# Sample values on column groups, masks of group A added by VectorE, and a last norm over two columns

**Trace summary.** How to read it: one execution, slowest core, us unless ns; L and a number is a source line. 1 busy time by engine, 2 the same in 40 slices (tenths; PEclk the granted TensorE clock), 3 DMA queues, 4 the chain that set the end, 5 groups by cost and what they waited for, 6 DMA issues and landing times.

```text
span 420.5 us, 8191 instructions; the slowest of 8 cores (417.5 to 420.5 us)
## 1 busy us (share of the span) xinstructions
PE 406.7 (97%) x3425; PEld 384.8 (91%) x3425; DVE 164.9 (39%) x348; ACT 128.8 (31%) x281; POOL 53.6 (13%) x75
## 2 busy tenths in 40 slices
PE   9899999999999999999999999999999999999992
PEld 8799989897999899889987889999999999999991
DVE  2557375463663394676234453621111100000035
ACT  2656453734432163343124443231111100000022
POOL 0003371120042000110273000000000000000032
PEclk9999999999999999999999999999999999999998
DMA  6997778550005310004410399888888838787501
GB/s 167 282 279 258 210 189 265 131 154 0 16 2 209 106 51 2 16 1 151 120 63 14 113 284 364 274 271 259 268 280 261 273 124 286 230 284 293 206 2 57
DMA packets 25941, 71.61 MB, mean 170 GB/s; under 512 B 3664, under 2 KB 9912, under 8 KB 25904
## 3 DMA queue, kind: packets, MB, share of 16 engines
q1 hardware_dynamic: 22544, 64.57, 47.4%
q0 software_dynamic: 2976, 6.22, 5.6%
q10 hardware_dynamic: 384, 0.29, 0.2%
HBM read 69.43 MB, written 3.32 MB: 173 GB/s over the span
## 4 chain that ended last, share of the span: by engine, by line
PE 86%; DVE 6%; DMA 3%; ACT 3%; issue 0%; SPq 0%; DVEq 0%; ACTq 0%
PE scores L1674 34%; PE projected L1133 11%; PE projected L1135 10%; PE projected L1134 10%; DMA keys_turned<-x_turned 3%; PE projected L1190 3%; PE turned L1315 3%; PE projected L1333 3%; PE projected L1369 2%; PE scores L1695 2%; PE scores L1291 2%; DVE work L1006 1%; PE scores L1282 1%; PE projected L1357 1%; DVE w_keys_lo L900 1%; PE projected L1344 1%
## 5 line engine op out<-in xcount | busy, mean ns | idle before, releaser
L1133 PE MATMUL projected<-w_values_hi,x_hi 128*128 128x256 f32 (+5 forms) x240 | 68.1, 285 | 1.8 <-DVE x_lo L840 1.6
L1135 PE MATMUL projected<-w_values_hi,x_lo 128*128 128x256 f32 (+5 forms) x240 | 66.6, 279 | 0.0
L1134 PE MATMUL projected<-w_values_lo,x_hi 128*128 128x256 f32 (+5 forms) x240 | 66.5, 278 | 0.0
L1674 PE MATMUL scores<-h_times_gain,weight_ring 128*128 128x144 f32 x512 | 63.0, 286 | 0.0
L1674 PE MATMUL scores<-hidden,weight_ring 128*128 128x144 f32 x512 | 62.9, 286 | 0.0
L1674 PEld LDWEIGHTS scores<-h_times_gain,weight_ring 128*128 128x128 f32 x512 | 62.9, 190 | 0.0
L1674 PEld LDWEIGHTS scores<-hidden,weight_ring 128*128 128x128 f32 x512 | 62.8, 190 | 0.0
L1133 PE MATMUL projected<-x_hi,w_keys_hi 128*128 128x260 f32 x192 | 55.5, 289 | 0.5 <-DVE queries_turned L917 0.5
L1135 PE MATMUL projected<-x_hi,w_keys_lo 128*128 128x260 f32 x192 | 54.1, 282 | 0.0
L1134 PE MATMUL projected<-x_lo,w_keys_hi 128*128 128x260 f32 x192 | 54.1, 282 | 0.0
L1133 PEld LDWEIGHTS projected<-w_values_hi,x_hi 128*128 128x128 f32 (+1 forms) x240 | 42.2, 176 | 4.4 <-DVE x_lo L840 2.1
(11 more groups left out here) (250 smaller groups left out, 578.2 us busy)
## 6 DMA issues: line engine op xcount, KB each, us to landing
weight_ring<-w_up SPq DMA_DIRECT2D x32, 512.0 KB, 4.8
weight_ring<-w_down SPq DMA_DIRECT2D x32, 512.0 KB, 5.8
weight_ring<-w_v SPq DMA_DIRECT2D x8, 512.0 KB, 5.7
work<-x_rows SPq DMA_DIRECT2D x8, 512.0 KB, 8.3
weight_ring<-w_q SPq DMA_DIRECT2D x8, 512.0 KB, 6.3
weight_ring<-w_out SPq DMA_DIRECT2D x8, 512.0 KB, 10.9
weight_ring<-w_ple_gate SPq DMA_DIRECT2D x8, 512.0 KB, 6.5
weight_ring<-w_k SPq DMA_DIRECT2D x6, 512.0 KB, 9.8
```

What stands on the lines that cost most here:

```text
L1133: nc.tensor.matmul(out, ah, bh, start=first, stop=False)
L1134: nc.tensor.matmul(out, ah, bl, start=False, stop=False)
L1135: return nc.tensor.matmul(out, al, bh, start=False, stop=last)
L1674: last = nc.tensor.matmul(product_bank(step), w[:, (k % KD) * P:(k % KD) * P + P], operand[:, k, :], start=k == 0, stop=k == blocks - 1)
```

**Old kernel.**

| what | value |
|---|---|
| time, median of 3 (lowest to highest) | 421.23 us (420.76 to 421.73) |
| the profiled execution's own time, its span | 422.3 us, 420.5 us (slowest core) |
| TensorE (PE) busy | 406.7 us, 97% |
| VectorE (DVE), ScalarE (ACT), GpSimd (POOL) busy | 164.9, 128.8, 53.6 us |
| granted clock of TensorE, by core | 0.993 to 0.995 |

**Task.**

```python
def _rmsnorm(x, g):
    y = x * lax.rsqrt(jnp.mean(x * x, axis=-1, keepdims=True) + RMS_EPS)
    return y * g

def _stick_breaking(q, k, v, q_pos, k_pos):              # group A
    z = jnp.einsum('bqhd,bkhd->bhqk', q, k) * scale
    mask = k_pos[None, :] < q_pos[:, None]
    log_keep = jnp.where(mask, -jax.nn.softplus(z), 0.0)
    after = lax.cumsum(log_keep, axis=3, reverse=True) - log_keep
    w = jnp.where(mask, jnp.exp(jax.nn.log_sigmoid(z) + after), 0.0)
    return jnp.einsum('bhqk,bkhd->bqhd', w, v)

# per layer, for the prompt and for the samples
xn = _rmsnorm(h, g_attn)
aq, ak, av, bq, bk, bv, cq, ck, cv, dq, dk, dv, df = split(xn @ w_in)
o = concat(attention A, B, C, D)
h = h + o @ w_out
h = h + jnp.square(jax.nn.relu(_rmsnorm(h, g_mlp) @ w_up)) @ w_down
h = h + jax.nn.sigmoid(h @ w_ple_gate) * (p_l @ w_ple_proj)
y = _rmsnorm(h, g_final)
```

**Modification.** The sample rows of values (tile 8) are projected from the weights as they lie in the ring, in plain float32: eight blocks of 128 features go to four column groups of 32, two to each, which leaves four partial sums on the partitions. ScalarE copies them to SBUF, and a matmul with a row picker adds them (step VS); tile 8 moves to the front of its group, and the ring tiles are held until it is done. For the prompt heads of A, VectorE adds the mask as it moves the scores to SBUF, in place of two matmuls per head, and ScalarE and VectorE then work on that copy; the second head of a pair is two steps later in the list instead of one. In the last norm the sums of squares come out as columns of two, the root and the reciprocal work on these, and TensorE turns the result back to rows. The order of loads of x rows, of key chunks in A and of embeddings shifts with this.

```diff
-                out.append((t + (y - u if g == "A" else 0), 1, ("X", g, y)))
+                out.append((t + (2 * (y - u) if g == "A" else 0), 1, ("X", g, y)))
...
+            if name == "w_v":
+                eng.wait_ge(p_full, PROJ["V", GROUPS[at // 2], 8] + 1)
...
+        v = [v[8], v[0], v[1], ("VS", g), ("W", "k", g, 0)] + v[2:8]
...
+                def sample_parts(step):
+                    g, out = step[1], bank(step)
+                    bank_free(step)
+                    pe.wait_ge(x_own, 1)
+                    pe.wait_ge(wf_in, 16)
+                    at = P if g == "B" else 0
+                    for k in range(KD):
+                        t = TILES.index(("w_v", 2 * GROUPS.index(g) + k // 4, True))
+                        pe.wait_ge(w_in[t % RING], 16 * (t // RING + 1))
+                        rows, x = slice(32 * (k % 4), 32 * (k % 4) + 32), xown[:, k, OWN - 32:]
+                        first = k % 4 * 2 * P
+                        last = nc.tensor.matmul(out[rows, at:2 * P], x, ring[:, t % RING, first + at:first + 2 * P], start=k < 4, stop=k >= 4, skip_group_check=True)
+                        if g == "D":
+                            last = nc.tensor.matmul(out[rows, 2 * P:2 * P + 4], x, wf[:, k, :], start=False, stop=k >= 4, skip_group_check=True)
+                    last.then_inc(p_full, 1)
+
+                def sum_sample_parts(step):
+                    g = step[1]
+                    bank_free(step)
+                    pe.wait_ge(rounded, 1)
+                    evacuated(pe, ("V", g, 8))
+                    w = slice(P if g == "B" else 0, 2 * P + (4 if g == "D" else 0))
+                    nc.tensor.matmul(bank(step)[0:DEC_S, w], vpick[:, :], vpart[:, w], start=True, stop=True).then_inc(p_full, 1)
...
+                    if t == 8 and step != sample_values(g):
+                        w = slice(P if g == "B" else 0, 2 * P + (4 if g == "D" else 0))
+                        nc.scalar.copy(vpart[:, w], bank(step)[:, w]).then_inc(read_sem(step), 1)
+                        return
...
+                    if g == "A" and u < SAMPLE:
+                        scores_full(dve, g, u)
+                        if u == 0:
+                            dve.wait_ge(mask_in, 64)
+                        if u >= 2:
+                            dve.wait_ge(weights["A"], u - 1)
+                        nc.vector.tensor_tensor(second(g, u), scores_of(g, u), key_masks[:, :], ALU.add).then_inc(score_read_sem(g, u), 1)
...
-                        nc.scalar.activation(b, scores_of(g, u), ACT.Abs).then_inc(a_abs, 1)
+                        nc.scalar.activation(b, second(g, u) if u < SAMPLE else scores_of(g, u), ACT.Abs).then_inc(a_abs, 1)
...
-                            nc.tensor.matmul(out[:, halves_of[0]], ident_r[:, :], slots[:, :], start=False, stop=True, skip_group_check=True)
-                            last = nc.tensor.matmul(out[:, halves_of[1]], ident_r[:, :], mask[:, :], start=False, stop=True, skip_group_check=True)
...
-                    own_rstd(1)
+                    dve.wait_ge(res_root, 2)
+                    nc.vector.reciprocal(r[:, 1, 0:2], r[:, 1, 0:2]).then_inc(res_rstd, 1)
+                    dve.wait_ge(res_turned, 1)
...
+                    def sum_last_total():
+                        pe.wait_ge(res_total[1], KD - 2)
+                        for n, at in enumerate((0, DEC_S)):
+                            nc.tensor.matmul(NS[1][:, n:n + 1], total[:, at:at + P], ones[:, 0:1], start=n == 0, stop=False, skip_group_check=True)
+                        pe.wait_ge(last_sq, 2)
+                        for n, at in enumerate((0, DEC_S)):
+                            last = nc.tensor.matmul(NS[1][:, n:n + 1], sq[:, KD - 1, at:at + P], ones[:, 0:1], start=False, stop=True, skip_group_check=True)
+                        last.then_inc(res_sum[1], 1)
+
+                    def turn_last_rstd():
+                        pe.wait_ge(res_rstd, 2)
+                        for out in (NS[0], PB[0]):
+                            nc.tensor.matmul(out[:, 0:P], r[:, 1, 0:1].broadcast_to((P, P)), ident, start=True, stop=True)
+                            nc.tensor.matmul(out[:, P:OWN], r[:, 1, 1:2].broadcast_to((P, P)), ident[:, P - DEC_S:], start=True, stop=True, skip_group_check=True).then_inc(res_turned, 1)
```

More of the change, by code:

```diff
@@ L117, in value_tiles, with sample_values, last_values @@
     return (6, 7, 8) if g == "B" else range(9)
+def sample_values(g):
+    return ("VS", g)
+def last_values(g):
+    return ("V", g, 7)
 def key_blocks(g):
@@ L155, in attention_steps @@
         for y in heads_in_scores(g, u):
-            out.append((t + (y - u if g == "A" else 0), 1, ("X", g, y)))
-            late = (y - u) * (1 if g == "A" else 0.1)
+            out.append((t + (2 * (y - u) if g == "A" else 0), 1, ("X", g, y)))
+            late = (y - u) * (2 if g == "A" else 0.1)
             out.append((t + (1 if g == "A" else 0.5) + late, 2, ("X2", g, y)))
@@ L193, in project @@
             out += v_out(4) + [("XS", 3, 0), ("XS", 3, 1)] + v_out(5) + [k[0][2], ("SQ", 0), ("SQ", 2), ("SQ", 1)]
-            out += [v[6], ("SR", 1), ("E", 6), ("SQ", 3), v[7], ("SR", 3), ("E", 7), ("SQ", 4), ("SQ", 5), v[8], ("E", 8), ("SQ", 6), ("SQ", 7)]
-            out += [k[0][3], ("W", "k", g, 1), ("SQ", 8), q[0], ("SR", 5), q[1], ("SR", 7), ("R",), k[1][0], ("W", "v", nxt, 0), ("RT",), ("AS", 0)]
-            out += [k[1][1], ("AS", 1), ("W", "v", nxt, 1), k[1][2], ("LV",), k[1][3]]
-            return out
-        elif g != "B":
-            v = v[:2] + [("W", "k", g, 0)] + v[2:]
+            out += [v[6], ("SR", 1), ("E", 6), ("SQ", 3), v[8], ("E", 8), v[7], ("SR", 3), ("E", 7), ("SQ", 4), ("SQ", 5), ("VS", g), ("E", 9), ("SQ", 6), ("SQ", 7)]
+            out += [k[0][3], ("W", "k", g, 1), ("SQ", 8), q[0], ("SR", 5), q[1], ("SR", 7), ("R",), k[1][0], ("W", "v", nxt, 0), k[1][1], ("RT",), ("AS", 0)]
+            out += [k[1][2], ("AS", 1), ("W", "v", nxt, 1), k[1][3], ("LV",)]
+            return out
+        if g == "B":
+            return [v[0], v[2], v[1]] + k[0] + [("VS", g)] + q
+        v = [v[8], v[0], v[1], ("VS", g), ("W", "k", g, 0)] + v[2:8]
         out = v + k[0][:1]
-        out += [("G",), k[0][1], ("F",)] + k[0][2:] if g == "D" else k[0][1:]
+        out += [("G",)] + k[0][1:3] + [("F",)] + k[0][3:] if g == "D" else k[0][1:]
         if g == "B":
@@ L207, in project @@
         return out + ([("FT",)] if g == "D" else [])
-    a = attention_steps("A", {0: 0, 2: 6, 4: 11}, {0: 4, 1: 5, 2: 10, 3: 11, 4: 15}, {0: 6, 2: 12, 4: 16})
+    a = attention_steps("A", {0: 0, 2: 6, 4: 11}, {0: 4, 1: 6, 2: 10, 3: 12, 4: 15}, {0: 7, 2: 14, 4: 16})
     c = difference_steps()
     d = attention_steps("D", {0: 1, 2: 3, 4: 5}, {0: 2.5, 1: 2.5, 2: 4.5, 3: 4.5, 4: 7}, {0: 4, 2: 6, 4: 8})
-    b = attention_steps("B", {0: 8, 2: 10, 4: 12}, {0: 11.5, 1: 11.5, 2: 14, 3: 14, 4: 16}, {0: 15.5, 2: 15.5, 4: 18})
+    b = attention_steps("B", {0: 8, 2: 10, 4: 12}, {0: 11.5, 1: 11.5, 2: 14, 3: 14, 4: 16}, {0: 15.5, 2: 15.5, 4: 17})
     def merge(items, steps, out):
@@ L220, in merge @@
                 out.append(item)
-                if item[0] not in ("V", "K", "Q", "PLE", "HALF"):
+                if items and items[0] == ("VS", "B"):
+                    out.append(items.pop(0))
+                if item[0] not in ("V", "K", "Q", "PLE", "HALF") or item in (("V", "B", 8), ("PLE", 0), ("PLE", 1)):
                     continue
@@ L232, in schedule @@
     norm = [(0, 7, ("CN",)), (1, 7, ("HN",))]
-    others = [("PLE", n) for n in range(3)] + [s for n in range(5) for s in (("HALF", n), ("PLE", n + 3))] + [("HALF", n) for n in range(5, KD)]
+    others = [("PLE", n) for n in range(6)] + [("HALF", 0), ("PLE", 6), ("HALF", 1), ("PLE", 7)] + [("HALF", n) for n in range(2, KD)]
     merge(project("B") + others, norm + d + b, out)
@@ L249, in encoder @@
         SCHED = schedule()
-        PROJ = numbered(s for s in SCHED if s[0] in ("V", "K", "Q", "TAB", "F", "FT", "O", "PLE", "HALF", "HN"))
+        PROJ = numbered(s for s in SCHED if s[0] in ("V", "VS", "K", "Q", "TAB", "F", "FT", "O", "PLE", "HALF", "HN"))
         SPLITS = numbered(s for s in SCHED if s[0] == "W")
@@ L364, in encoder @@
             rstd = sb("x_rstd", [P, TOK], until=early)
+            vpart, vpick = sb("sample_values_in_four_parts", [P, 2 * P + 4], until=early), sb("sample_row_picker", [P, DEC_S], until=early)
             xsum, rcol = sb("x_squares_sums", [P, 9], until=early), sb("x_rstd_columns", [P, 9], until=early)
@@ L389, in encoder @@
             weights = {g: sem(f"weights_ready_{g}") for g in GROUPS}
-            a_abs, a_exp, a_ln, a_sp, a_sum = (sem("stick_" + n) for n in ("abs", "exp", "ln", "softplus", "summed"))
+            a_abs, a_exp, a_ln, a_sp, a_sum, a_left = (sem("stick_" + n) for n in ("abs", "exp", "ln", "softplus", "summed", "subtracted"))
```

(98 more changed lines are left out.)

2 lines of the change are left out of this document (1 added, 1 removed).

**Outcome.** The edit cost 1.3% of the run time.

| what | before | after |
|---|---|---|
| time, median | 421.0 us | 426.98 us |
| ratio, 95% interval | | 1.0134 (1.0118 to 1.0150) |
| span of the profiled execution, all cores | 417.5 to 420.5 us | 422.0 to 426.0 us |
| mean granted clock of TensorE, by core | 0.993 to 0.995 | 0.982 to 0.988 |

The change made the kernel slower on every core. Executions in which some cores ran at a lower clock are in no ratio: here one of 440.14 us, which does count in the median beside 425.99, 426.18 and 427.77 us, and in the last experiment three of 441.32 to 443.64 us.

What follows compares the result with a forecast made beforehand. TensorE, busy 97% of the span, was taken as the bound. Sample values 4.0 us, masks 2.2 and tail 0.8 made 7.0 us, less perhaps 0.3 of new waits: 414.5 us, between 411.5 and 418.0.

Steps and rivals of the forecast that it cites:

- mask adds given to VectorE: Masks of A: VectorE gets four adds of 1,024 columns instead of mask matmuls, while TensorE has projections to run.
- column groups that run one after another: Sample values: eight matmuls and sum take 3.9 us against 2.78; with weight-split delays 424 us; chance of slower 0.05.
- VectorE's adds as a danger: Part of the 424 us case: VectorE's adds delay the weight splits by some 1 us in each of two stages.
- Sample values: Projection of 16 sample rows on column groups: gain 1.2 us each for A and C, 4.0 us over all groups.
- Masks: Prompt heads of A: mask matmuls leave TensorE, 1.1 us per pair of heads, 2.2 us for two pairs.
- New waits: TensorE: perhaps 0.3 us lost where weight tiles are held in the ring for longer.
- Tail: Last norm after the last product: shorter reciprocal, one addition fewer, some returned by turning back on TensorE; gain 0.8 us.

Runs made afterwards that it cites:

- the last experiment: Against the changed kernel, group C alone projects its sample values as the kernel before does, without a summing step; 428.26 us in one execution, without an interval.

**Why the prediction was wrong.**

**The main cause of the slowdown is the place of the second head's mask add in VectorE's list, behind the first head's scan.** TensorE then waited 5.6 us for ScalarE and ran the next tile at 1.2 GHz, which took 5.29 us in place of 2.8: 8.1 us together on the slowest core. With nothing but both adds moved ahead of the scan the ratio to the kernel before went from 1.0134 to 0.998 and the time to 420.1 us (before: 421.0); with the masks back on TensorE it was 419.4 us. The traces agree on every core: from group C's first values to the output projection it was 192.2 to 192.3 us before, 197.2 to 198.4 with the change, 191.6 to 191.7 with the adds moved ahead and 191.5 to 191.6 with the masks back on TensorE.

The first line of the change's diff is what put the add there. In the list of before, the second head's turn stands ahead of the first head's softplus and scan; at two steps after the first head, in place of one, it stands behind them. The kernel with the masks back on TensorE kept the two steps and lost the wait, so it takes both, the add on VectorE and its place. No run has the adds on VectorE with the old distance.

**The step that failed** was that the mask adds given to VectorE cost nothing, because TensorE has projections to run meanwhile. VectorE was indeed free: 39% busy before and after. But a busy share does not say what stands ahead of an instruction in its engine's list. Before, ScalarE read the scores of both heads from PSUM and started the second head 3.7 us after the first, whatever VectorE did; with the change it was 9.25 us. The change made VectorE the first link of each head's chain. As its list runs in order, the add at 82.1 us stood behind 4.8 us of the first head's softplus, scan and subtraction, which themselves waited for ScalarE's 3.3 us. ScalarE's list runs in order too, and the copies that free projection banks stand in it behind the second head's Abs. So two engines in turn held TensorE, each less than half busy over the span. The Trainium skill, PSUM — Partial Sum Buffer, section "Engine vs sequencer instructions", says that the queues of ScalarE, VectorE and GpSimd are "strict FIFO". The trace agrees: the add for scores that were ready at 72.8 us began at 82.1.

**The rival that the prediction named**, column groups that run one after another, did not happen. It had also named VectorE's adds as a danger, but in another place (1 us of delay in the splitting of weights into high and low parts, in two stages) and at a quarter of the price.

**Sample values.** Predicted were 1.1 us for eight matmuls on four column groups and 0.44 us for the sum, in place of 2.78. Measured: 1.00 and 0.53 us in group A. The mechanism and the size were right there. With the adds moved ahead, C's took 1.00 and 0.63 us in place of 2.78, D's 1.13 and 0.61 in place of 3.02 (a gain of 1.3 us, where 0.6 was predicted) and B's 0.57 and 0.39 in place of about 1.7 (0.7, where 1.0 was). Together that is about 4.4 us, where 4.0 was predicted. Some luck was in it: the matmuls from which the overlap was read have 64 rows per head, on the upper and the lower half of the rows in turn, so they did not show that column groups with all 128 rows overlap as well. The Trainium skill, TensorE: Matmul & The Clock Gate, section "Part 3: Packing small matmuls — row/col tiling", says that matmuls on different tiles of the array overlap. The trace agrees: eight would take an estimated 3.5 us one after another (8 times the predicted 0.44), and they took 1.00.

**Masks.** Predicted were 1.1 us of matmul per pair of heads off TensorE; the next instruction of TensorE indeed follows the scores of a pair 1.97 us after their start, where it was 3.0 us before. But the gain does not reach the end: with the adds well ordered on VectorE the kernel took 420.1 us and with the masks on TensorE 419.4 us, with intervals that overlap (0.9963 to 0.9996 and 0.995 to 0.998 of the time before). The traces show where it went: from group C's first values to the output projection TensorE waits 5.2 to 5.3 us with the adds on VectorE, and 3.2 us with the masks on TensorE, on every core. So some 2.1 us of matmul were traded for 2.0 us of waits, 1.5 of them one wait for ScalarE's copy of group A's turned weights.

**New waits.** Predicted were 0.3 us. Even with the adds moved ahead, TensorE waited 1.7 us for copies of values, 1.5 and 0.8 us before A's outputs, and 0.8 us for query weights. With 1.2 us of smaller ones its waits come to 6.0 us from A's queries to the output projection, on its slowest core, against 2.8 us on that of before. This term, which the prediction put down to weight tiles held for longer, was too small by some 3 us.

**Tail.** Predicted was a gain of 0.8 us. From the last block's Sigmoid on ScalarE to the end it was 8.65 us before (411.85 to 420.5) and 8.44 after (417.56 to 426.0): 0.2 us. VectorE's final multiplication does begin 0.7 us earlier (3.89 us after that Sigmoid before, 3.23 after). But GpSimd multiplies the last blocks, and it now waits for a second turn on TensorE and a ScalarE copy (421.24) ahead of it; its product was done 5.15 us after the Sigmoid before and 4.90 after. On some other cores the tail became longer. Before, it took 8.6 to 8.7 us on all eight; with the change 8.4 to 9.2; with the adds moved ahead 8.4 to 8.5 on four cores and 9.1 to 9.3 on the other four, the slowest (9.29) among them. On that core TensorE's matmuls that turn the result back to rows ran at a granted clock of 0.50 (411.8 to 413.7 us): the first took 0.79 us, in place of 0.49. So there the term was a loss of 0.6 us.

**What stays open.** By these terms the kernel with the adds moved ahead should be about 2.7 us below the time before: the predicted 7.0, with 0.4 more for the sample values and 0.1 less for the masks, less 3.2 of waits, less 1.4 of the tail, which lost 0.6 us instead of gaining 0.8. It was 0.9 us below. Most of what is missing lies between group C's first values and the output projection, where sample values and masks less the waits make 2.0 us and the stretch became 0.6 to 0.7 us shorter. The matmuls that restart after each wait and the other order of outputs and embeddings may hold the rest; no run here separates them.

**What to carry to other kernels.**

When work moves from a bound engine to an idle one, ask not how busy the receiver is but what stands ahead of the new instruction in its list, and what stands behind its consumer in the next list. An instruction that others wait for belongs as early in an in-order list as its input allows, above all ahead of a long chain of another head. A wait on TensorE can cost more than its length: here 5.6 us of waiting made the next tile 2.5 us longer, at half clock.

**What the runs showed of the hardware that was not expected.**

- The clock fell behind both long waits of TensorE. After 5.60 us without a matmul (changed kernel) it stood at 0.50 from 87.9 to 93.2 us; after 4.47 us (group C's sample values as before), at 0.50 from 91.1 to 95.0 us. After single waits of 1.3 and 1.5 us (adds moved ahead) the stretches from 80 to 90 and from 90 to 100 us show 1.00.
- The clock also fell early on two cores, each the slowest of its run, behind two waits for the low parts of x. On the changed kernel's these were 0.66 us (at 11.8) and 1.87 us (at 16.9), and the stretch from 15 to 20 us ran at 0.83, that from 20 to 27 at 0.88. With group C's sample values as before they were 1.04 and 1.74 us, and the same stretches ran at 0.84 and 0.87. All other cores of the five traces kept 1.00 there, behind one wait of at most 1.63 us or two of at most 0.66 and 1.07 us.
- In the tail, TensorE's short matmuls between waits of 0.6 and 0.7 us were followed by a clock of 0.50 on some cores and of 1.00 on others of the same execution (with the adds moved ahead, from 411.8 us on the slowest core, and 1.00 from 410.2 us on core 0).
- Four column groups with all 128 rows in use overlap almost fully: eight float32 matmuls of 256 columns took 1.00 us, where a quarter of an estimated 3.5 us would be 0.87.
